# The meta rows of a retention state by plain float32 products, and the first three chunks of x on a second DMA queue

### Which function is being tuned?

```python
def retention_block(q, k, v, state, log_gamma):
    ...
    new_state = jnp.exp(lg * c_len)[..., None] * state + jnp.einsum(
        'bhmd,bhmv->bhdv', kf * jnp.exp(lg * (c_len - 1.0 - n))[..., None], vf)
    return inner + cross, new_state

# D_MODEL = 1024, SEQ = 1024, N_META = 16, DEC_SEQ = 32, RET_HEADS = 4 (128 wide keys, 256 wide values)
xn = rmsnorm(h, norm1_g)                 # h: 16 meta tokens, then the 1024 prompt frames
z  = xn @ w_in                           # rk, rv: keys and values of retention
rk = rotary(rk, pos) * RET_QK_DIM ** -0.5
state = sum over earlier rows m of  decay(m) * rk[m]^T rv[m]      # per head, 128 x 256
# fox branch: softmax attention over all earlier rows, 8 heads, with a forget gate
# then gates, an output projection and a squared-ReLU MLP
```

### What was edited?

The meta rows leave `kx`. VectorE multiplies their rotated keys by the decay weights into a zeroed tile `k_meta` (sample rows have weight 0), and each head's state ends with one plain float32 product of `k_meta` with `rv[0]`, the values of the few rows. TensorE waits for that tile (`km_ok`) and for the values (`wait_dense_read`). The first three chunks of x are issued by ScalarE's queue, the first one ahead of the gains; SyncE's queue keeps the weight rows and the other five chunks. The last pair of cache keys is loaded after the keys of head 6 and not before those of head 2, and at head 1 the first half of the gate unit is done ahead of the transposes of head 0's probabilities. Tiles of eight blocks shrink to seven, and x is read again in 14 pieces, not 16.

```diff
+X_BY_ACT = 3
@@ SyncE
             for k in range(KC):
                 c = row_of_unit(k % 4)
                 sp.dma_start(w_raw[k // 4][:, c], unit_src(k // 4)[:, c]).then_inc(w_row_landed[k], 16)
-                sp.dma_start(x1_raw[:, k, :], x_first[k]).then_inc(x1_in[k], 16)
+                if k >= X_BY_ACT:
+                    sp.dma_start(x1_raw[:, k, :], x_first[k]).then_inc(x1_in[k], 16)
@@ GpSimd
-            nc.gpsimd.memset(kxr_hi[:, B_FEW, :].bitcast(F32), 0.0).then_inc(kxz_ok, 1)
...
-            for i in range(2 * (NB - 1)):
+            for i in range(2 * OTHERS):
...
-            load_cache(FH // 2 - 1)
             nc.gpsimd.memset(ncs[:], 0.0).then_inc(ncz_ok, 1)
             for h in range(2, FH):
                 pool.wait_ge(sc_done, h - 1)
                 pool.wait_ge(sc_read, h - 1)
                 load_keys(h)
                 load_sums(h)
+                if h == FH - 2:
+                    load_cache(FH // 2 - 1)
@@ TensorE
             def kx(half):
-                for b in range(NB - 1):
-                    i = half * (NB - 1) + b
+                for b in range(OTHERS):
+                    i = half * OTHERS + b
...
-                        if b == B_FEW:
-                            mm = nc.tensor.matmul(ps[:, SC + c, :], xs_hi[0:STACK, i % AGAIN, c * P:c * P + P], kxr_hi[0:STACK, b, :],
-                                                  start=False, stop=True)
-                            continue
...
-                        mm = three(ps[:, SC + h, 0:RV], kh, kl, wh, wl, k == 0, k == KC - 1)
-                    mm.then_inc(s_done, 1)
+                        three(ps[:, SC + h, 0:RV], kh, kl, wh, wl, k == 0, False)
+                    if h == 0:
+                        pe.wait_ge(km_ok, 1)
+                    wait_dense_read(pe, N_RV + 2 * half)
+                    nc.tensor.matmul(ps[:, SC + h, 0:RV], k_meta[:, h * P:h * P + P], rv[0][:, h * RV:h * RV + RV],
+                                     start=False, stop=True).then_inc(s_done, 1)
...
             for h in range(FH):
                 scores(h)
+                if h == 1:
+                    turned_unit(U_RG + h, N_RG + 2 * h, xm, parts=(0,))
                 if h:
                     turn_probs(h - 1, 0)
                     turn_probs(h - 1, 1)
-                turned_unit(U_RG + h, N_RG + 2 * h, xm)
+                turned_unit(U_RG + h, N_RG + 2 * h, xm, parts=(1,) if h == 1 else (0, 1))
@@ ScalarE
+            act.dma_start(x1_raw[:, 0, :], x_first[0]).then_inc(x1_in[0], 16)
             act.dma_start(g1T[:], norm1_gT).then_inc(first_in, 16)
+            for k in range(1, X_BY_ACT):
+                act.dma_start(x1_raw[:, k, :], x_first[k]).then_inc(x1_in[k], 16)
...
-            key_weights(B_FEW)
-            x_again_high(B_FEW)
@@ VectorE
-                nc.vector.tensor_scalar(kprior[0:NM, B_FEW, :], kprior[0:NM, B_FEW, :], x_root(B_FEW, NM), None, ALU.mult).then_inc(kp_ok, 1)
...
-            key_rows_low(B_FEW)
-            x_again_low(B_FEW)
...
+            link(nc.vector.memset(k_meta[:], 0.0))
+            nc.vector.tensor_tensor(per_head(k_meta[0:FEW, :]), per_head(rows_k[0][0:FEW, :]), kprior[0:FEW, B_FEW, :].unsqueeze(2).to_broadcast([FEW, RH, P]),
+                                    ALU.mult).then_inc(km_ok, 1)
             split_to(U_RV + 1)
             kx_read(1)
```

More of the change, by code:

```diff
@@ L118 @@
 Y_PARTS = ((0, 4), (4, 5), (5, 6), (6, 7), (7, 8))
-ROW_PARTS = (0, 32, 64)
-STACK = ROW_PARTS[-1] + NM
 AGAIN = 6
@@ L227, in layer @@
         if i == 2:
-            kxr_hi = under("k_weighted_rows_hi", ctx, [P, NB - 1, RH * P], F32R)
+            kxr_hi = under("k_weighted_rows_hi", ctx, [P, OTHERS, RH * P], F32R)
         if i == 3:
@@ L287, in layer @@
     root_mine = place(116.5, "x_root_mine_bc", [P, MINE])
-    kxr = place(72, "k_weighted_rows", [P, NB - 1, RH * P])
+    kxr = place(72, "k_weighted_rows", [P, OTHERS, RH * P])
     rows_k = [place(88 + 2 * i, f"ret_k_rows{i}", [P, RH * P]) for i in range(2)]
@@ L293, in layer @@
     qraw = place(68, "rqT_unrotated", [P, RH, MINE])
+    k_meta = place(92, "meta_key_weights", [P, RH * P])
     rot_tmp = ynT[:].rearrange("p k t -> p (k t)")[:, 0:2 * RH * P].rearrange("p (x c) -> p x c", x=2)
@@ L303, in layer @@
     few_z = place(118.4375, "few_forget_logits", [FEW, FH])
-    kxr_lo = place(72, "k_weighted_rows_lo", [P, NB - 1, RH * P], F32R)
+    kxr_lo = place(72, "k_weighted_rows_lo", [P, OTHERS, RH * P], F32R)
     cosr = place(112, "cos_rows", [P, NB, P // 2])
@@ L415, in layer @@
     kxr_hi_ok = sem("k_weighted_hi_ready")
-    kxz_ok = sem("k_weighted_few_zeroed")
+    km_ok = sem("meta_key_weights_ready")
     kxr_lo_ok = sem("k_weighted_lo_ready")
@@ L501, in x_root @@
         return rtx[0:m, 5, b:b + 1]
[L503 to L509, removed]
     def few_parts(n, c0, c1):
@@ L609, in _ @@
                 sp.dma_start(w_raw[k // 4][:, c], unit_src(k // 4)[:, c]).then_inc(w_row_landed[k], 16)
-                sp.dma_start(x1_raw[:, k, :], x_first[k]).then_inc(x1_in[k], 16)
+                if k >= X_BY_ACT:
+                    sp.dma_start(x1_raw[:, k, :], x_first[k]).then_inc(x1_in[k], 16)
             def load(u):
                 if u == U_RV + 2:
-                    sp.wait_ge(kx_used, 2 * (NB - 1))
+                    sp.wait_ge(kx_used, 2 * OTHERS)
                 h = u - U_RG - 2
@@ L660, in _ @@
             nc.gpsimd.memset(gaps.bitcast(F32), 0.0).then_inc(pool_ok, 1)
-            nc.gpsimd.memset(kxr_hi[:, B_FEW, :].bitcast(F32), 0.0).then_inc(kxz_ok, 1)
             def load_again(i):
[L664 to L667, removed]
+                half, b = divmod(i, OTHERS)
+                c0, c1 = block_cols(b)
+                pool.dma_start(xs[i % AGAIN][:], x_tok[c0:c1, 512 * half:512 * half + 512]).then_inc(xs_in[i % AGAIN], 16)
             pool.wait_ge(x1_in[KC - 1], 16)
@@ L871, in kx @@
                             pe.wait_ge(kx_t, c + 1)
-                        if b == B_FEW:
-                            mm = nc.tensor.matmul(ps[:, SC + c, :], xs_hi[0:STACK, i % AGAIN, c * P:c * P + P], kxr_hi[0:STACK, b, :],
-                                                  start=False, stop=True)
-                            continue
                         xh, xl = xs_hi[:, i % AGAIN, c * P:c * P + P], xs_lo[i % AGAIN][:, c * P:c * P + P]
-                        mm = three(ps[:, SC + c, :], xh, xl, kxr_hi[:, b, :], kxr_lo[:, b, :], b == 0, False)
+                        mm = three(ps[:, SC + c, :], xh, xl, kxr_hi[:, b, :], kxr_lo[:, b, :], b == 0, b == OTHERS - 1)
                     mm.then_inc(kx_used, 1)
-                    if i == NB:
+                    if i == OTHERS + 1:
                         query_swapped(0)
@@ L1002, in turn_gates, with turned_unit @@
                 mm.then_inc(turn_done, 1)
-            def turned_unit(u, n, rhs, chunk_ok=None):
+            def turned_unit(u, n, rhs, chunk_ok=None, parts=(0, 1)):
                 pe.wait_ge(plain_in[slot_of(u)], 16 * turns_in_slot(u))
-                for c in range(2):
+                for c in parts:
                     dense_free(n + c)
@@ L1217, in key_weights @@
             def key_weights(b):
-                m = again_rows(b)
-                rows = kxr[0:m, b, :] if b < B_FEW else rows_k[0][0:m, :]
                 act.wait_ge(rot_ok, b + 1)
-                if b == B_FEW:
-                    act.wait_ge(kxz_ok, 1)
                 for h in range(RH):
                     c = slice(h * P, h * P + P)
-                    ins = nc.scalar.activation(kxr_hi[0:m, b, c], rows[:, c], ACT.Copy, scale=kprior[0:m, b, h:h + 1])
-                    if b == B_FEW:
-                        ins = nc.scalar.activation(kxr_hi[stacked(1), b, c], rows[:, c], ACT.Copy, scale=kprior[0:m, b, h:h + 1])
+                    ins = nc.scalar.activation(kxr_hi[:, b, c], kxr[:, b, c], ACT.Copy, scale=kprior[:, b, h:h + 1])
                 ins.then_inc(kxr_hi_ok, 1)
+            act.dma_start(x1_raw[:, 0, :], x_first[0]).then_inc(x1_in[0], 16)
             act.dma_start(g1T[:], norm1_gT).then_inc(first_in, 16)
+            for k in range(1, X_BY_ACT):
+                act.dma_start(x1_raw[:, k, :], x_first[k]).then_inc(x1_in[k], 16)
             act.wait_ge(pool_ok, 1)
@@ L1246, in x_again_high @@
             def x_again_high(i):
-                m = again_rows(i % (NB - 1))
                 act.wait_ge(xs_in[i % AGAIN], 16 * (i // AGAIN + 1))
[L1249 to L1252, removed]
+                nc.scalar.copy(xs_hi[:, i % AGAIN, :], xs[i % AGAIN][:]).then_inc(xs_hi_ok, 1)
             x_high(0)
@@ L1278, in _ @@
                     nc.scalar.copy(root_mine[:], turn(G_ROOT)[:, 0:MINE]).then_inc(turn_read[G_ROOT % 2], 1)
-            key_weights(B_FEW)
-            x_again_high(B_FEW)
             kx_high(0)
-            x_again_high(NB - 1)
-            x_again_high(NB)
+            x_again_high(OTHERS)
+            x_again_high(OTHERS + 1)
             for x in range(2):
```

(25 more changed lines are left out.)

### Where does the old version spend its time?

One profiled execution on the slowest core, in us unless ns is written; L12 is line 12 of the kernel. 1 busy time (PEld: TensorE's weight loads), 2 busy tenths in 40 slices (PEclk: granted clock), 3 DMA queues, 4 the chain that ended last, 5 costly groups with the idle time before them and its releaser, 6 DMA issues.

```text
span 617.4 us, 10295 instructions; the slowest of 8 cores (613.9 to 617.4 us)
## 1 busy us (share of the span) xinstructions
PE 609.8 (99%) x4236; PEld 565.0 (92%) x4236; DVE 266.1 (43%) x676; ACT 186.1 (30%) x510; POOL 57.7 (9%) x107
## 2 busy tenths in 40 slices
PE   8999999999999999999999999999999999999998
PEld 7887888888878888999999999999999999999997
DVE  4688976654765264342240137754202333330000
ACT  5488444331423343303112525344210111110000
POOL 0131201000011120200002011032000000000000
PEclk9999999999999999999999999999999999999999
DMA  7967252643132311503039939999999999999500
GB/s 237 309 217 253 88 184 74 187 147 92 35 102 72 119 51 41 155 1 93 1 111 282 321 99 233 235 282 308 321 320 327 343 341 338 341 338 332 189 19 19
DMA packets 24671, 116.64 MB, mean 189 GB/s; under 512 B 3464, under 2 KB 4904, under 8 KB 15536
## 3 DMA queue, kind: packets, MB, share of 16 engines
q1 hardware_dynamic: 15504, 85.70, 42.8%
q0 software_dynamic: 8976, 30.27, 17.4%
q10 hardware_dynamic: 144, 0.00, 0.0%
HBM read 108.48 MB, written 7.48 MB: 188 GB/s over the span
## 4 chain that ended last, share of the span: by engine, by line
PE 86%; DMA 7%; DVE 3%; SPq 2%; ACT 1%; issue 1%; POOL 0%; DVEq 0%; POOLq 0%
PE banks L1013 23%; PE banks L773 14%; PE banks L775 13%; PE banks L774 13%; PE banks L1177 9%; DMA fkT_head<-fox_keys_T 3%; PE banks L801 2%; PE banks L802 2%; DMA x_rows<-x_tok 2%; DMA x_first_T<-x_first 2%; PE banks L1073 2%; PE banks L955 1%; PE banks L850 1%; SPq L609 1%; DVE ret_normed_then_gated_T L1552 1%; PE banks L1062 1%
## 5 line engine op out<-in xcount | busy, mean ns | idle before, releaser
L773 PE MATMUL banks<-w_hi,x_first_lo 128*128 128x344 f32 (+1 forms) x176 | 63.1, 359 | 0.0
L775 PE MATMUL banks<-w_hi,x_first_hi 128*128 128x344 f32 (+1 forms) x176 | 61.8, 351 | 0.0
L774 PE MATMUL banks<-w_lo,x_first_hi 128*128 128x344 f32 (+1 forms) x176 | 61.6, 350 | 0.0
L773 PE MATMUL banks<-w_hi,x_rest_lo 128*128 128x512 f32 (+1 forms) x144 | 52.2, 363 | 0.0
L775 PE MATMUL banks<-w_hi,x_rest_hi 128*128 128x512 f32 (+1 forms) x144 | 51.1, 355 | 0.0
L774 PE MATMUL banks<-w_lo,x_rest_hi 128*128 128x512 f32 (+1 forms) x144 | 50.9, 353 | 0.0
L579 DVE TENSOR_TENSOR w_lo<-w_raw,w_hi 128x512 fp32r<-128x512 f32 (+2 forms) x22 | 32.8, 1515 | 27.2 <-ACT w_hi L574 27.2
L775 PEld LDWEIGHTS banks<-w_hi,x_first_hi 128*128 128x128 f32 x176 | 33.0, 188 | 3.2
L774 PEld LDWEIGHTS banks<-w_lo,x_first_hi 128*128 128x128 f32 x176 | 33.1, 188 | 2.9
L1332 ACT ACTIVATE row_squares<-banks 128x128 f32<-128x128 f32 x64 | 16.8, 278 | 62.6 <-PE banks L775 62.6
L773 PEld LDWEIGHTS banks<-w_hi,x_first_lo 128*128 128x128 f32 x176 | 33.1, 188 | 2.9
(11 more groups left out here) (339 smaller groups left out, 1271.3 us busy)
## 6 DMA issues: line engine op xcount, KB each, us to landing
w_raw<-w_own SPq DMA_DIRECT2D x21, 1024.0 KB, 20.3
w_plain<-w_own SPq DMA_DIRECT2D x21, 1024.0 KB, 20.7
w_extra<-w_own SPq DMA_DIRECT2D x18, 1024.0 KB, 20.6
w_raw<-w_strips SPq DMA_DIRECT2D x10, 1024.0 KB, 6.7
fkT_head<-fox_keys_T POOLq DMA_DIRECT2D x8, 536.0 KB, 6.7
neg_cumsum_bc<-neg_cumsum POOLq DMA_DIRECT2D x8, 536.0 KB, 9.4
w_raw<-w_fv SPq DMA_DIRECT2D x6, 688.0 KB, 6.0
x_rows<-x_tok POOLq DMA_DIRECT2D x8, 512.0 KB, 7.8
```

What stands on the lines that cost most here:

```text
L773: nc.tensor.matmul(out, a_lo, b_hi, start=first, stop=False)
L774: nc.tensor.matmul(out, a_hi, b_lo, start=False, stop=False)
L775: return nc.tensor.matmul(out, a_hi, b_hi, start=False, stop=last)
```

### How long did it take before?

| | |
|---|---|
| times, slowest core | 618.42 and 639.08 us, median 628.75 us |
| profiled execution | 619.31 us, span 617.4 us (cores 613.9 to 617.4 us) |
| granted TensorE clock | 1.000 on all cores |
| TensorE matmul / weight load | busy 609.8 us (99%) / 565.0 us (92%) |
| VectorE, ScalarE, GpSimd | busy 266.1, 186.1, 57.7 us |
| DMA | 116.64 MB, mean 189 GB/s |

### Faster or slower?

Change in run time: +0.41%.

The changed kernel takes 622.2 us in the median of 27 runs, the kernel before 619.95 us in the median of 26. The ratio is 1.0041, with a 95% interval from 1.003 to 1.0051: 0.4% slower.

A forecast was written before the change was run, and what follows sets the result against it. TensorE was taken to bound the kernel almost everywhere (busy 609.8 of 617.4 us). Terms 0.2 + 0.5 + 0.6 = 1.3 us off 618.9 us gave 617.6 us, no change, range 614 to 629 us.

The forecast's parts named there:

- two queues issue sooner but move the same bytes: 0.5 us off: Kernel start: with x and weight rows issued from two queues, TensorE's 1.1 us wait for scaled x shrinks, 0.5 us off.
- one term for the wait: Kernel start: TensorE's 1.1 us wait in two pieces for the first scaled x chunks, of which 0.5 us goes.
- The meta rows: Eight stacked float32r products leave (2.0 us), four plain float32 ones come (1.7 us, perhaps 0.1 us gaps): net 0.2 us off.
- the small instructions of ScalarE and VectorE: Meta rows: those that leave or come were taken to run beside TensorE's work; no time counted for them.
- The new wait on the few rows' values: Before the first new plain product: should be covered by the own rows' strip block and 24 products of the first head.
- The heads: Late cache load and moved half unit cut waits for low keys (1.1 us) and first probabilities (0.2 us): about 0.6 us off.
- The way to slower that the prediction named: Start: ScalarE's chunks and SyncE's rows slow each other, later weight rows some 3 us late each: 628 us; slower by over 2%: 0.03.
- a stall of 4 us on the values: Part of the 628 us slower case: the new wait for the few rows' values stalls 4 us.

### Why was the prediction wrong?

The prediction was 617.6 us against 618.9, no change by the 2% bound but 1.3 us faster in its sum. The kernel became slower, by 0.41% (1.003 to 1.0051), some 2.5 us. The time of 622.2 us lies in the stated range, but by luck: the upper end was set for other reasons, and the direction was wrong.

**The main cause is the start.** Moving three chunks of x to ScalarE's queue, alone, on the kernel before, gave 622.16 us and a ratio of 1.0061 (1.0043 to 1.0079). Taking it back out of the changed kernel left 1.0017 (1.0002 to 1.0032).

**The step that failed was "two queues issue sooner but move the same bytes: 0.5 us off".** The bytes are the same (0.65 MB on one queue in the first 5 us before, 0.42 and 0.24 MB on two after, in the mean of the cores); their order is not. On one queue row 0 of the weights and chunk 0 of x, which the first product needs, stand first. On two queues SyncE issues four weight rows by 2.6 us, and rows 1 to 3 take engine time while chunk 0 and the gains, which are needed first, are under way. In the profiled runs chunk 0 was scaled at 4.6 to 6.9 us before and at 5.7 to 10.0 us after, later on each of the eight cores, by 0.5 to 4 us. TensorE's first product moved from 6.5 to 9.1 us in the mean of the cores. That the order decides is shown by holding rows 1 to 7 back until chunk 0 had landed (with the gains first): chunk 0 was scaled at 4.5 to 6.6 us on all cores, against 6.8 to 9.5 us without the hold. It is no cure: row 1 then came late, and the time stayed at 622.39 us. The Trainium skill has the rule behind it, in "DMA: Bandwidth & Descriptors", section "Issuing engines are not separate DMA queues": transfers from several issuing engines run on the same 16 DMA engines and interleave, and issuing from two saves only sequencer time. With that rule the trace agrees: the issue of the first four rows was over at 2.6 us and not at 4.0, and chunk 0 came sooner on no core.

**It was not the place of the gains in the queue.** This was my first reading of the trace after, since ScalarE's longest wait at the start is for the gains there (2.33 us on core 2). With the gains issued first they landed after 3.0 to 4.6 us, and then chunk 0 was the late one; the time was 622.43 us. The releaser named in the profile was the last of two late transfers, and not the cause of either.

**What the prediction left out is the clock.** It gave the start one term for the wait and none for the clock. TensorE waited 3.7 us in one piece on core 2, its granted clock then stood at 0.50 (1.2 GHz) from 10 to 15 us, and it did 12 matmuls there in place of 23. From its first product to the fourth group of products it took 11.15 us, and 8.30 us where 30 warming products in place of 12 bridged the wait; so the clock cost core 2 2.85 us besides the wait, of which that kernel got 2.15 us back, as its first product started 0.7 us later. That kernel took 621.09 us with a ratio of 1.0042 (1.0027 to 1.0058), which can't be told from the 1.0041 of the changed kernel; the share of the clock in the time stays open. That an idle TensorE drops to the lower of its two levels is also what the Trainium skill states, in "TensorE: Matmul & The Clock Gate", section "What's actually happening"; the trace agrees, with 0.50 after the wait and 1.00 on core 5, which waited 1.2 us at most and ended at 614.8 us, as before (614.7).

**Some of the loss is given back before 80 us.** Core 2 is 5.95 us behind at the fourth group of products, but 3.57 at the query heads. Of the 2.4 us, 0.9 are the four stacked products that left; the others are waits of the kernel before in this stretch, 1.0 us of them for the low key weights.

**The meta rows: the sizes were right, and a gain was left out.** The forecast was 0.2 us off: eight stacked products for 2.0 us out, four plain ones for 1.7 to 1.8 us in. Four stacked products took 0.93 us: the shortest stretch from the fourth group to the query heads is 59.88 us before and 58.95 after. The plain ones cost 1.7 us: from the swaps of the query heads to the transposes behind the state core 2 takes 45.16 us before and 45.92 after, and 0.93 us of stacked products left in it. So 1.9 us leave and 1.7 come. The prediction took it that the small instructions of ScalarE and VectorE ran beside TensorE's work. In fact TensorE waited for such instructions on five cores before, up to 1.0 us at a time, and the stretch up to the query heads took 60.48 us in the mean; in the changed kernel it is 58.95 us on all eight, and the kernel with x on one queue has the same 58.95 us on a core whose fourth group starts as early as 14.79 us. A further 0.4 us between the query heads and their swaps went on seven cores (13.05 us on core 2 before, 12.65 after). Alone, the meta rows' part gave 618.92 us and a ratio of 0.9993 (0.9977 to 1.001), so the gain is too small to show in the time. The new wait on the few rows' values never acts: on core 2 they are ready at 115.6 us and the first plain product starts at 119.0 us.

**The heads: wrong sign.** The forecast was 0.6 us off. The moved half unit ended the 0.2 us wait for the first probabilities but brought one of 0.8 us for the gated logits, on all eight cores, since its bank is freed by a VectorE step that had been hidden behind the transposes. The shortest stretch from the square sums to the dense layers is 109.5 us in each of the five kernels with the edits of the heads, and 108.9 us in each of the three without: 0.6 us on. The low keys are still late on two cores (1.2 and 1.1 us) with the last pair of cache keys loaded late, where they were on five before. But with the queue part alone, the cache load where it was, they were late on one core only, so no run shows what the moved load is worth. A wait for the cache values, 0.5 to 1.5 us, came on 6 of the 40 cores profiled with these edits and on none of the 24 without; that the moved load makes it is likely and not shown.

**The way to slower that the prediction named** had the right place, queues that slow each other, but the wrong victims: it made the second and third weight rows late, and what TensorE waited for was chunk 0 and the gains. Its other half, a stall of 4 us on the values, did not occur.

### What carries over to other kernels?

At the start of a kernel, what counts is when the first pair of operands is complete, not how soon transfers are issued. Here a second queue let later transfers take engine time from that pair; keep what is needed first and what comes after it in one queue in order of need. Price a wait of TensorE at the start as the wait plus what the matmuls behind it cost at the lower clock, and before an independent unit is moved ahead of a step to fill a gap, look at which engine frees the bank that it writes.

### What did the runs show of the hardware that was not expected?

A tiny transfer can be as late as a large one: the gains, 4 KB, landed 3.1 to 5.5 us after their issue alone on their queue, 4.4 to 8.8 us behind a 256 KB chunk, and 3.0 to 4.6 us ahead of it. With the rows held back they took 3.2 us on core 0, and the 256 KB of row 0 took 3.1 us.

The two queues did not share evenly, and not the same on each core. With the gains first, core 0 had moved 0.43 MB of SyncE's queue and 0.05 MB of ScalarE's in the first 5 us, though chunk 0 was issued at 1.18 us; over the cores it was 0.40 to 0.54 MB against 0.04 to 0.22 MB.

A fall of the clock that lasts under 10 us and shows as 0.994 or 0.997 in the mean over the span is worth looking for: the cores with these values ended 2.8 and 4.4 us after those without, by the mean ends of 615.1, 617.9 and 619.5 us. This holds the longer wait as well as the slower products.
